# Hybrid decoder layer on eight cores: the order of the first loads, the depth of the input pipeline, and the engine that casts the mLSTM state

## The edit

Four things are moved. The loads: SyncE fetches tiles 0, 1 and 2 and then waits for the u weights before it fetches tile 3 and later ones, and GpSimd fetches the q weights after the root of tile 1 instead of at once. The first tiles: VectorE does tiles 0 to 2 one after the other instead of scaling one tile ahead, TensorE does the u units of block 4 ahead of tile 2 and spreads the q units of block 4 between tiles 3 and 6, and ScalarE's order follows. From block 0 on, TensorE has tile 7 + 4b + i after unit i of block b, as before, while ScalarE has the square of tile 8 + 4b + i there, where it had 10 + 4b + i. ScalarE also loads its table with a small Square of its own before the first tile. The cast of the state to bf16 goes from ScalarE, one step later, to GpSimd at the end of the step in which VectorE updates the state.

```diff
--- before.py
+++ after.py
@@ -564,7 +564,10 @@
         def sp_load(sp):
             load_x(sp, 0)
             sp.dma_start(out=cst[:], in_=consts[:, :]).then_inc(*land("const"))
-            for i in range(1, 6):
+            load_x(sp, 1)
+            load_x(sp, 2)
+            sp.wait_ge(*due(f"w{W_SLOT[('u', 0)]}", "u", 0))
+            for i in range(3, 6):
                 load_x(sp, i)
             sp.dma_start(out=sn_tok[:], in_=sn[:, :]).then_inc(*land("sn"))
             for i in range(6, 18):
@@ -605,7 +608,13 @@
 
         def dve_load(dve):
             dve_xb(dve, 0)
-            for i in range(18):
+            dve_xnT(dve, 0)
+            dve_xb(dve, 1)
+            dve_xnT(dve, 1)
+            dve_xb(dve, 2)
+            dve_xnT(dve, 2)
+            dve_xb(dve, 3)
+            for i in range(3, 18):
                 if i < 17:
                     dve_xb(dve, i + 1)
                 dve_xnT(dve, i)
@@ -1216,7 +1225,7 @@
             pe.wait_ge(*is_free(("S", h, ct)))
             v_ready(pe, h, ct)
             pe.matmul(out=ps[:, 3, 0:257], lhsT=s_of(ct)[:, :], rhs=v_of(h, ct)[:, 0:257], start=True, stop=False)
-            pe.wait_ge(*due("act_Cbf", h, ct - 1))
+            pe.wait_ge(*due("pool_Cbf", h, ct - 1))
             for dc in range(2):
                 ins = pe.matmul(out=ps[:, 3, 0:257], lhsT=qT[:, dc, c0:c0 + 128], rhs=C_bf[(ct - 1) % 2][:, dc, 0:257], start=False, stop=(dc == 1))
             ins.then_inc(*tick("pe_NR", h, ct))
@@ -1240,18 +1249,18 @@
                     dve.wait_ge(*due("pool_nP", h - 2))
                 dve.tensor_copy(out=C[:], in_=ps[:, 4:6, 0:257]).then_inc(*freed(("U", h, ct)))
             else:
-                dve.wait_ge(*due("act_Cbf", h, ct - 1))
+                dve.wait_ge(*due("pool_Cbf", h, ct - 1))
                 dve.scalar_tensor_tensor(out=C[:], in0=C[:], scalar=dec(h, ct), in1=ps[:, 4:6, 0:257], op0=ALU.mult,
                                          op1=ALU.add).then_inc(*freed(("U", h, ct)))
 
-        def act_Cbf(act, h, ct):
-
-            act.wait_ge(*is_free(("U", h, ct)))
+        def pool_Cbf(pool, h, ct):
+
+            pool.wait_ge(*is_free(("U", h, ct)))
             if ct >= 2:
-                act.wait_ge(*due("pe_NR", h, ct - 1))
+                pool.wait_ge(*due("pe_NR", h, ct - 1))
             elif h >= 1:
-                act.wait_ge(*due("pe_NR", h - 1, 15 + ct))
-            act.activation(out=C_bf[ct % 2][:, :, 0:257], in_=C_st[h % 2][:], func=AF.Copy).then_inc(*tick("act_Cbf", h, ct))
+                pool.wait_ge(*due("pe_NR", h - 1, 15 + ct))
+            pool.tensor_copy(out=C_bf[ct % 2][:, :, 0:257], in_=C_st[h % 2][:]).then_inc(*tick("pool_Cbf", h, ct))
 
         def pool_nP(pool, h):
 
@@ -1432,11 +1441,23 @@
             pe_tile(pe, 1)
             pe_gate(pe, 0)
             pe_gate(pe, 1)
+            pe_unit(pe, ("u", 0, 4))
+            pe_unit(pe, ("u", 1, 4))
             pe_tile(pe, 2)
-            for b in BL:
+            pe_gate(pe, 2)
+            pe_tile(pe, 3)
+            pe_unit(pe, ("q", 0, 4))
+            pe_tile(pe, 4)
+            pe_gate(pe, 3)
+            pe_unit(pe, ("q", 1, 4))
+            pe_tile(pe, 5)
+            pe_gate(pe, 4)
+            pe_tile(pe, 6)
+            pe_gate(pe, 5)
+            for b in range(4):
                 for i, u in enumerate(units_load(b)):
                     pe_unit(pe, u)
-                    j = 3 + 4 * BL.index(b) + i
+                    j = 7 + 4 * b + i
                     if j < 18:
                         pe_tile(pe, j)
                         pe_gate(pe, j - 1)
@@ -1499,12 +1520,22 @@
                 pe_out(pe, j, 1)
 
         def scalar_program(act):
-            for j in range(6):
-                act_tile(act, j)
-            for b in BL:
+            act.wait_ge(*due("dve_const", "half"))
+            act.activation(out=rst[:, 79:80], in_=mhalf[:, :], func=AF.Square)
+            act_tile(act, 0)
+            act_tile(act, 1)
+            act_tile(act, 2)
+            act_unit(act, ("u", 0, 4))
+            act_unit(act, ("u", 1, 4))
+            for i in range(3, 7):
+                act_tile(act, i)
+            act_unit(act, ("q", 0, 4))
+            act_unit(act, ("q", 1, 4))
+            act_tile(act, 7)
+            for b in range(4):
                 for i, u in enumerate(units_load(b)):
                     act_unit(act, u)
-                    j = 6 + 4 * BL.index(b) + i
+                    j = 8 + 4 * b + i
                     if j < 18:
                         act_tile(act, j)
             act_gates1(act)
@@ -1536,10 +1567,6 @@
                     act_vk(act, h, SC)
                 if s < 68:
                     act_vk(act, h, t)
-                if s >= 2:
-                    h2, t2 = step_of(s - 2)
-                    if t2 < 16 and h2 < 4:
-                        act_Cbf(act, h2, t2)
                 if s < 68 and t >= 1:
                     act_Csb(act, h, t - 1)
                 for u in after:
@@ -1617,11 +1644,12 @@
         def gpsimd_program(pool):
             pool.dma_start(out=wg[:], in_=wgt.rearrange("p (k c) -> p k c", c=8)).then_inc(*land("wg"))
             load_w(pool, "u", 0)
-            load_w(pool, "q", 0)
             pool.wait_ge(*due("dve_const", "half"))
             later = {6: ("k", 0), 9: ("u", 1), 14: ("za", 0), 17: ("u", 2)}
             for i in range(18):
                 pool_tile(pool, i)
+                if i == 1:
+                    load_w(pool, "q", 0)
                 if i in later:
                     load_w(pool, *later[i])
                 if i == 12:
@@ -1701,6 +1729,8 @@
                         if t1 == 16:
                             pool_rstd(pool, h1, SC)
                             pool_nP(pool, h1)
+                    if h1 < 4 and t1 < 16:
+                        pool_Cbf(pool, h1, t1)
                 if s >= 56:
                     pool_out(pool, s - 56)
             for j in range(15, 17):
```

## The program it belongs to

```python
def mixer_layer(h, pool_prev, pos0, mlstm_run, norm_w, w_in, b_if, w_pool, pool_scale, mhln_w, w_out):
    xn = rms_norm(h, norm_w)
    proj = xn @ w_in
    u_a, z_a, q, k, v, o, z_b, i_pre, f_pre = jnp.split(proj, cuts, axis=-1)
    pooled, pool_rows = causal_multiscale_pool(u_a, pool_prev, pos0)
    mixed = jnp.einsum('btgc,gcd->btgd', ...)            # w_pool, per group
    y_a = mixed * pool_scale * silu(z_a)
    state, ht = mlstm_run(qh, kh, vh, ig, lf)
    hn = (ht - mu) * rsqrt(var + EPS) * mhln_w
    y_b = hn * sigmoid(o) * silu(z_b)
    y = jnp.concatenate([y_a, y_b], axis=-1) @ w_out
    return h + y, pool_rows, state

# inside mlstm_chunk, the carried state:
    num = inter[..., None] * einsum('bhtd,bhde->bhte', q, C) + einsum('bhts,bhse->bhte', s, v)
    C_new = decay[..., None, None] * C + einsum('bhs,bhsd,bhse->bhde', w_end, k, v)
```

## Where the time went without the edit

| | us |
|---|---|
| median of 3 runs (lowest, highest) | 706.9 (705.93, 707.8) |
| the profiled execution: its own time | 707.19 |
| its span on the slowest core (spans of all cores) | 705.4 (700.0 to 705.4) |
| TensorE busy | 665.9 (94%) |
| VectorE busy | 406.8 (58%) |
| ScalarE busy | 325.6 (46%) |
| GpSimd busy | 179.4 (25%) |
| chain that ended last | TensorE 88%, DMA 5%, issue 2%, VectorE 2%, ScalarE 1% |

### One profiled run, no edit

The page is one execution under the profiler, slowest core; times in us unless marked ns, Lnnn a source line. Parts: engine busy times, 40 slices in busy tenths (PEclk is TensorE's granted clock), DMA queues, the critical chain, the costliest instruction groups (busy, mean ns, idle before and its releaser), DMA issues.

```text
span 705.4 us, 15761 instructions; the slowest of 8 cores (700.0 to 705.4 us)
## 1 busy us (share of the span) xinstructions
PE 665.9 (94%) x4407; PEld 387.2 (55%) x4481; DVE 406.8 (58%) x930; ACT 325.6 (46%) x682; POOL 179.4 (25%) x405
## 2 busy tenths in 40 slices
PE   1798999999999999999999999999999999999995
PEld 1554444544444556766567666567666655555542
DVE  2762525637357456666666566566565556766753
ACT  2753433333323355566566665565664533433321
POOL 2531000000000223332333332433333323322220
PEclk9999999999999999999999999999999999999998
DMA  8997213204112134343465532465433955766652
GB/s 192 286 236 142 46 30 63 44 1 91 31 32 59 31 77 105 106 121 91 105 146 132 125 100 85 105 158 120 125 99 86 188 195 188 223 192 200 186 180 89
DMA packets 50818, 84.82 MB, mean 120 GB/s; under 512 B 4110, under 2 KB 39058, under 8 KB 50722
## 3 DMA queue, kind: packets, MB, share of 16 engines
q1 hardware_dynamic: 45266, 64.41, 29.7%
q0 software_dynamic: 5472, 19.42, 16.4%
HBM read 75.83 MB, written 27.85 MB: 147 GB/s over the span
## 4 chain that ended last, share of the span: by engine, by line
PE 88%; DMA 5%; issue 2%; DVE 2%; ACT 1%; SPq 0%; POOL 0%; POOLq 0%; ACTq 0%; DVEq 0%
PE ps L754 46%; PE ps L1392 16%; PE ps L1099 7%; DMA yT<-xp 4%; PE ps L787 2%; PE ps L1230 2%; PE ps L1221 2%; PE ps L1289 2%; PE ps L1284 2%; PE ps L1081 1%; DMA reg_a<-sC 1%; PE ps L1103 1%; PE ps L774 1%; PE ps L1353 1%; PE ps L1133 1%
## 5 line engine op out<-in xcount | busy, mean ns | idle before, releaser
L754 PE MATMUL ps<-xnT,wslot 128*128 128x512 bf16 (+2 forms) x1670 | 361.1, 364 | 5.0 <-issue 0.9
L754 PEld LDWEIGHTS ps<-xnT,wslot 128*128 128x128 bf16 x1728 | 158.8, 98 | 160.5 <-issue 5.7
L1392 PE MATMUL ps<-wslot,yT 128*128 128x512 bf16 x529 | 120.3, 379 | 0.7
L1329 POOL TENSOR_TENSOR stt<-stt,mhalf 128x1 f32<-128x1 f32 x68 | 38.9, 572 | 271.3 <-DVE stt L1322 271.3
L1392 PEld LDWEIGHTS ps<-wslot,yT 128*128 128x128 bf16 x544 | 52.6, 98 | 58.0
L1363 DVE SCALAR_TENSOR_TENSOR yT<-ps,mh,yT 128x128 bf16<-128x128 bf16 x136 | 41.3, 345 | 74.2 <-PE ps L1353 74.2
L1099 PE MATMUL ps<-wslot,xnT 128*128 128x256 bf16 (+1 forms) x464 | 60.1, 273 | 0.0
L1187 POOL TENSOR_SCALAR reg_g<-reg_a,Wf 128x256 bf16<-128x256 bf16 x64 | 59.3, 927 | 0.0
L1099 PEld LDWEIGHTS ps<-wslot,xnT 128*128 128x128 bf16 (+1 forms) x464 | 44.6, 97 | 16.1
L1151 DVE SCALAR_TENSOR_TENSOR reg_a<-ps,EX,cst 128x128 bf16<-128x128 f32 x68 | 23.7, 349 | 48.7 <-PE ps L1133 45.5
L981 DVE TENSOR_TENSOR_SCAN yT<-reg_a 128x2448 f32<-128x2448 f32 x6 | 31.5, 5258 | 34.0 <-ACT reg_a L868 33.7
(11 more groups left out here) (174 smaller groups left out, 856.4 us busy)
## 6 DMA issues: line engine op xcount, KB each, us to landing
reg_a<-sC SPq DMA_DIRECT2D x64, 256.0 KB, 3.2
C_sample<-reg_a SPq DMA_DIRECT2D x64, 256.0 KB, 2.3
wslot<-wi POOLq DMA_DIRECT2D x28, 512.0 KB, 7.4
yT<-xp SPq DMA_DIRECT2D x16, 512.0 KB, 12.1
xnT<-xp SPq DMA_DIRECT2D x16, 512.0 KB, 5.2
y_prompt<-xnT SPq DMA_DIRECT2D x16, 512.0 KB, 5.5
wslot<-wo POOLq DMA_DIRECT2D x8, 512.0 KB, 9.2
C_prompt<-reg_a SPq DMA_DIRECT2D x4, 256.0 KB, 4.2
```

The source lines that it names most:

```text
L754: ins = pe.matmul(out=ps[:, bank, 0:n], lhsT=wt[:, k, f0:f0 + 128], rhs=xnT[:, k, c0:c0 + n], start=(k == 0), stop=(k == 7))
L1329: pool.tensor_tensor(out=s[:, 11:12], in0=s[:, 10:11], in1=mhalf[:, :], op=ALU.pow).then_inc(*tick("pool_pow", i))
L1392: ins = pe.matmul(out=ps[:, bank, :], lhsT=yT[:, ic, c0:c0 + 128], rhs=wt[:, o0:o0 + 512], start=(ic == 0), stop=(ic == 15))
```

## Forecast, written ahead of the run

TensorE was taken as the limit nearly everywhere, with the load stage deciding. Terms +10 (loop), -2 (head) and -1 (recurrence) gave +7 us, leaned slightly lower to 713.0 us, range 707.5 to 718.0.

## Timing with the edit

The edit cost 1.9% of the run time.

The change makes the kernel slower: 721.61 us in the median against 707.05 us, a ratio of 1.0192 with a 95% interval of 1.0174 to 1.0209. In the profiled executions the slowest core spans 720.7 us against 705.4, and the mean of the eight cores is 717.05 against 702.41, 14.64 us more.

A forecast was written before the change was run, and what follows sets the result against it.

The forecast's parts named there:

- the head start: Head: table load off the path and two u units filling a wait start block 0 perhaps 2 us earlier.
- The gain in the recurrence: Recurrence: taking the state cast from ScalarE gives back about 1 us, 2 at most.
- the loop: Load stage: copy-out, square, transposes and unit take 7.25 us per two units, costing some 10 us over about ten units.
- The gap in the loads: Head: the DMA queue gap while x tiles wait for u weights takes back part of the 2 us earlier start.
- the lean: Whole kernel: forecast set slightly below the summed +7 us, since the chain's steps may overlap better than counted.
- The rival that was named: Load stage and recurrence: squares keep up, earlier start and lighter ScalarE give 703.5 us; faster by over 0.3% had chance 0.13.

## Review

### Why the prediction had the cause right and the size wrong

The direction and the main mechanism were right, the size was not: 713.0 us was forecast with a range of 707.5 to 718.0, and 721.61 us was measured against 707.05. The main cause is that ScalarE squares each input tile two places later than before: one place ahead of TensorE instead of three. While tiles come in, each projection unit then takes 3.60 us with its tile instead of 2.51, over eleven units. With the order of the squares alone changed in the old kernel it took 722.6 us, ratio 1.0219 (1.0197 to 1.0240), and with it alone put back in the new one 710.64 us, ratio 1.0045 (1.0028 to 1.0061). Of the three terms of the sum, the head start failed outright: it was counted as 2 us gained and came out as 1.3 us lost. The gain in the recurrence did not come either, and the loop was counted 1.9 us too small.

**The loop was foreseen, and its turn was right to 2%.** The prediction said that the square of a tile would stand behind the copy-out of a unit, and that copy-out, square, root, scaling, transposes and the next unit would go round in 7.25 us for every two units. In the trace of after it is 7.09 to 7.15 us where the granted clock was 1.00, and its links are 0.59, 3.36 and 3.15 us, where 0.7, 3.4 and 3.15 had been counted. This was put together from single rows of the old trace, where no such loop existed, by adding the links with the gaps between their rows and not the busy times alone.

**The loop's total was counted too small.** The prediction priced it at "some 10 us" over "about ten units". The same rows give eleven units at 3.6 us in the place of 2.5 us, 12 us, and measured were 39.55 - 27.61 = 11.9 us in the mean of the cores between the start of block 0 and tile 17. Rounding down the units and the result cost 2 us. The clock has a small part in the 11.9 us: on each core one turn in this stage fell into a stretch of lower granted clock and took 8.0 to 8.4 us, as the one from 37.40 to 45.38 us on the slowest core (granted clock 0.50 from 40 to 42 us).

**The head start did not come.** Block 0 was to start 2 us earlier, since ScalarE's table load is off the path and two u units fill a wait; it started 1.3 us later. The gap in the loads, where SyncE waits for the u weights before it fetches tile 3, was named but priced as "part of that". It took more than there was: tile 3 was issued only at 12.89 us and the last of the three tiles behind the wait was out at 14.30 us, tile 3 was transposed at 23.39 us instead of 22.08, and the rate between 10 and 20 us fell from 260 to 190 GB/s. With the old loads put back in the new kernel block 0 started at 28.20 us, 0.2 us ahead of the kernel before. So the early table load and the new order of the first units give 0.2 to 0.3 us at most, which is within the scatter of the profiled executions, and the moved loads (the x tiles behind the u weights, and the later q weights; the two were not run apart) take 1.5 us. Data set the pace there, not ScalarE: in the new kernel the table load starts at 1.32 us already instead of 5.57, yet the square of the first prompt tile waits for its data until 13.14 us, against 13.73 before. The Trainium skill, "ScalarE: Activation LUTs", section "What ACT_TABLE_LOAD costs", gives about 1283 ns for such a load; the trace shows 1.28 us in both kernels, and agrees.

**The recurrence gave nothing back.** About 1 us was counted for the lighter ScalarE. The stretch became 1.5 us longer in the mean of the cores in the profiled execution, but that is not the cast's price: in three other kernels with the cast on GpSimd it took 417.9, 418.1 and 418.3 us, against 418.2 us in the kernel before. Putting the cast back on ScalarE changed nothing that can be measured (722.16 us against 721.61). TensorE was busy 98.95 us of 100 in this stage before and ScalarE 59.31, so a lighter ScalarE had nothing to give. On GpSimd the cast takes as long as on ScalarE, 613 ns in the median against 633 ns for 128x514 elements. The Trainium skill, "GPSIMD Engine Reference", section "4.1 Engine selection", says, beside VectorE, that GpSimd is roughly at line rate in operations with one input. No run here puts the cast on VectorE, so only the comparison with ScalarE is measured.

**The sum.** Forecast: +10 for the loop, -2 for the head, -1 for the recurrence, and then leaned lower to +6.1. Measured, in the mean of the cores: +1.3 for the head, +11.9 for the loop, nothing between tile 17 and the recurrence, +1.5 in the recurrence, 14.6 us. So the head erred by 3.3 us, the recurrence by 2.5 (of which 1.5 is the scatter of one execution as far as the other runs show), the loop by 1.9, all to the same side, and the lean, taken since the chain's steps might overlap, added 0.9 us more. The range of 5.5 us below and 5 us above was too narrow for three terms of which only one rested on a chain that had been added up.

**The rival that was named** said that the squares would keep up, since ScalarE is only half busy. It fell: between 50 and 60 us ScalarE was busy 4.61 us of 10, and TensorE still waited about 1.0 us, through GpSimd and VectorE, on every second tile (0.98 us at 66.91 us). The busy time did not show the lead.

### What to carry to other kernels

Where one engine copies out the results and also prepares the next inputs, count how many steps ahead its preparation stands in its program, and compare that lead with the latency of the chain that hangs on it. Here the copy-out and the way from the square to the transposes take 4.0 us, against 2.5 us for a unit with its tile, and a lead of one place made a loop of latencies that no busy share showed. Such a loop can be priced before anything is run: add the links from rows, gaps included, divide by the units in one turn, subtract the old pace, and multiply by the exact number of turns. A wait that gives one load the bandwidth for itself should be priced with the time from issue to landing of what stands behind it: here the second prompt tile was issued at 12.89 us and squared at 20.02 us, and the DMA engines moved 39 GB/s between 12 and 14 us, against 227 before.

### What the runs showed of the hardware

A tile's way is longer than its busy times: square, sum read-out, two small GpSimd operations and the scaling are busy 1.05 + 0.19 + 0.19 + 0.55 + 0.75 = 2.7 us for one tile, while from the start of the square (63.55 us) to the end of the scaling (66.66 us) there are 3.1 us, and the transposes start 0.25 us after that. Two kernels with a different order of loads, the new one and the old one with only its squares moved, ran the loop at the same 3.60 us a unit.

The granted clock was a small part of it. On each core of the new kernel it fell while the loop ran: to 0.50, the lower of its two levels, between 40 and 42 us on the slowest core, after TensorE had been busy 1.81 us of 2 between 34 and 36 us, 0.60 us between 36 and 38 and 1.58 us between 38 and 40. That turn took 7.98 us instead of 7.1. From 50 to 70 us the clock was 1.00, and the turn took 7.1 us. Over the span the means of the eight cores were 0.995 before and 0.993 after.
